# Reordering the mixer of a two-layer decoder trunk: attention ahead of the recurrent branch, a later softmax division, the convolution on GpSimd

## The chip, the cores and the metric

The kernel runs on one core of a Trainium2 chip. Its time is the device time of one execution in microseconds (us). The core has five instruction queues that run side by side and meet only at semaphores: TensorE (PE in the profile, its weight loads PEld), VectorE (DVE), ScalarE (ACT), GpSimd (POOL) and SyncE (SP), which here only issues DMAs. Every queue is in order: an instruction that waits holds up all behind it on its engine.

## The reference, cut to what matters

Two layers over 256 tokens of width 1024. Each layer first runs a mixer with two parallel branches, and then a feed-forward part: dense in layer 0, eight experts in layer 1.

```python
h = rmsnorm(x); z = h @ w_in                     # 1024 -> 512 + 512 + 256 + 128 + 32
x_lru, y_gate, c_q, c_kv, k_rope = split(z)
xc = causal_depthwise_conv(x_lru, conv_w, conv_b)          # 4 taps
r, i = sigmoid(xc @ wa + ba), sigmoid(xc @ wx + bx)        # 8 blocks of 64
a = exp(-8 * r * softplus(-lam)); u = sqrt(1 - a*a) * i * xc
hl = scan(a, u);  lru_out = hl * gelu(y_gate)
q  = rmsnorm(c_q) @ w_uq;  k_nope, v = split(rmsnorm(c_kv) @ w_ukv)
p  = softmax(causal((q_nope k_nope^T + rope(q) rope(k)^T) * scale))   # 8 heads
x  = x + concat(lru_out, p @ v) @ w_out
x  = x + ffn(rmsnorm(x))
```

## The kernel before, in words

**Weights.** They stream from HBM in chunks of 128 x 2048 float32 (fewer columns for some) into `raw`, a ring of seven. For precision each chunk is split in two: ACT copies it, rounded, into `w_hi` (helper `hi(first, c)`, L640), and DVE subtracts, `w_lo = raw - w_hi` (helper `lo`, L868). `w_hi` and `w_lo` are rings of three, so `hi` of a chunk waits until PE has used the chunk three before it (semaphore `used`). A product (helper `three`, L1250 to L1252) is three matmuls: high by low, low by high, high by high. In the mixer `sm_hi` and `sm_lo` hold the split latents of `q` and `kv`.

**Order.** Nothing is scheduled by a program: the order on each queue is the order of the code. The mixer uses 12 chunks. PE runs: the latent columns (chunks 0, 1), `x_lru` (2, 3), transposes of the latents, half of `y_gate` (4), the query product (5), gate product 0 (L1406, needs the convolution), the other half of `y_gate` (6), gate product 1, the key and value product (7), and then the heads.

**The heads.** A software pipeline of 11 iterations. In iteration i PE does `qk_turn(i)` (four transposes, L1434 and L1436), `scores(i-1)` (L1445, L1446), `p_turn(i-2)` (three transposes, L1455) and `values(i-3)` (L1464, L1465). Between them: ACT copies `qkT` (L752); DVE adds the mask and takes the row maximum into `mx` (`mask_max`, L1038), and scales it to `nmx` (L1041); ACT takes the exponential and the row sum (`exps`, L758); DVE takes the reciprocal (L1046) and scales `pr` (`normalise`, L1048); PE turns `pr`; ACT copies `pT` (L767); PE multiplies by `vv`, with the output already transposed for the next product.

**The recurrent branch.** DVE does the four convolution taps on `xl` (L961, L963) among the splits. ACT then does its tanh functions (L710, L716, L728) and a square root (L732) before the heads, and its exponentials (L742) and gelu's tanh (L736) inside them. DVE runs the scan (L991 to L1002) between heads. POOL has gelu's polynomial (L596 to L598), the gated input (L602, L603) and the split of the result (L610, L611).

**The end.** `out_product(0)` and `(1)` (the recurrent half of `w_out`) run in iterations 8 and 9, `(2)` and `(3)` (the heads) after them, each for both blocks of 128 tokens. DVE adds both blocks to the residual (L1079), the norm follows, and PE transposes the normed rows (L1335).

Of the kernel before, what the change touches and what calls it, by code (L numbers as in the profile page):

```python
# [47 lines left out]
def trunk(nc, x, positions, norm_mix, w_in, conv_w, conv_b, lru_wa, lru_ba, lru_wx, lru_bx,  # L48
# [23 lines left out]

    def ffn_order(units, lag):
# [20 lines left out]
    with ctx:  # L94
# [31 lines left out]
        qcat = xn[:, :, 0:N_HEADS * QK].rearrange("p b (h d) -> p b h d", h=N_HEADS)  # L126
        qkT = sb("qkT", [QK, 2, 2 * SEQ])
# [27 lines left out]
        rs = sb("rs", [P, 2, 2])  # L155
        ri = sb("ri", [P, 2, 2])
# [90 lines left out]
        queries_copied = sem("queries_copied")  # L247
        queries_ready = sem("queries_ready")
        keys_copied = sem("keys_copied")
        values_copied = sem("values_copied")  # L250

        conv_done = sem("conv_done")
        gates_summed = sem("gates_summed")
        input_gate_ready = sem("input_gate_ready")
        decay_ready = sem("decay_ready")
# [6 lines left out]
        lru_done = sem("lru_done")  # L262
        lru_split = sem("lru_split")
# [6 lines left out]
        probs_ready = sem("probs_ready")  # L270
        probs_turned = sem("probs_turned")
        probs_copied = sem("probs_copied")
        head_summed = sem("head_summed")
        heads_hi_made = sem("heads_hi_made")
# [70 lines left out]
        def mix_sources(l):  # L345

            win, wout = by_tile(w_in[l]), by_tile(w_out[l])
            for c0, wd, k in ((2 * LW, ZT, 0), (2 * LW, ZT, 4), (0, LW, 0), (0, LW, 4), (LW, LW, 0)):
                yield wd, 4, win[:, k:k + 4, c0:c0 + wd]
            yield N_HEADS * QK, QL // P, by_tile(w_uq[l])  # L350
            yield LW, 4, win[:, 4:8, LW:2 * LW]
            yield w_ukv.shape[2], KVL // P, by_tile(w_ukv[l])
            for k in range(0, KT, 2):
                yield D, 2, wout[:, k:k + 2, :]
# [136 lines left out]
        def _(sp):  # L491
# [40 lines left out]
            sp.wait_ge(gates_summed, 2)  # L532
# [24 lines left out]
        def _(pool):  # L557
# [23 lines left out]
            for l in range(DEPTH):  # L581
# [12 lines left out]

                pool.wait_ge(gate_branch_copied, l + 1)
# [4 lines left out]
                pool.wait_ge(input_gate_ready, l + 1)  # L600
                pool.wait_ge(conv_done, l + 1)
                step(pool.tensor_scalar(tb[:], tb[:], 1.0, 1.0, ALU.mult, ALU.add))  # L602
                pool.tensor_tensor(tb[:], tb[:], xc[:], ALU.mult).then_inc(gated_input_ready, 1)  # L603

# [4 lines left out]
                pool.wait_ge(lru_done, l + 1)  # L609
                step(pool.tensor_copy(act_hi[:, 0:LT, :], ts[:]))  # L610
                pool.tensor_tensor(act_lo[:, 0:LT, :], ts[:], act_hi[:, 0:LT, :].bitcast(F32), ALU.subtract).then_inc(lru_split, 1)  # L611
                if l == DEPTH - 1:

                    pool.dma_start(rw.rearrange("p (k e) -> p k e", k=KT), router_w[0].rearrange("(k p) e -> p k e", p=P)).then_inc(router_in, 16)
# [15 lines left out]
        def _(act):  # L630
# [29 lines left out]
            for l in range(DEPTH):  # L660
# [26 lines left out]
                hi(first, 4)  # L687

                act.wait_ge(used, first + 4)
                for j in range(2):  # L690
                    ins = act.activation(xl[:, 2 * j:2 * j + 2, CONV_W - 1:],
                                         bank[4 + j][:].rearrange("p (t n) -> p t n", t=2), ACT.Copy)
                ins.then_inc(conv_input_copied, 1)
# [7 lines left out]
                hi(first, 5, QL // P * N_HEADS * QK)  # L701
                hi(first, 6)
                hi(first, 7, KVL // P * w_ukv.shape[2])
                hi(first, 8)

                act.wait_ge(gates_summed, 2 * l + 1)
                act.wait_ge(lru_constants_ready, 1)
                for t in range(LT):
                    c = l * LT + t
                    ins = act.activation(ta[:, t, :], bank[t // 2][:, (t % 2) * SEQ:(t % 2 + 1) * SEQ], ACT.Tanh,  # L710
                                         scale=0.5, bias=lru_c[:, 1, c:c + 1])
                step(ins)

                for t in range(LT):
                    c = l * LT + t
                    ins = act.activation(tr[:, t, :], ta[:, t, :], ACT.Tanh, scale=lru_c[:, 0, c:c + 1],  # L716
                                         bias=lru_c[:, 0, c:c + 1])
                ins.then_inc(decay_ready, 1)

                act.wait_ge(used, first + 7)  # L720
                for j in range(2):
                    ins = act.activation(yg[:, 2 * j:2 * j + 2, :], bank[6 + j][:].rearrange("p (t n) -> p t n", t=2), ACT.Copy)
                ins.then_inc(gate_branch_copied, 1)

                act.wait_ge(gates_summed, 2 * l + 2)
                for t in range(LT):
                    c = l * LT + t
                    ins = act.activation(tb[:, t, :], bank[2 + t // 2][:, (t % 2) * SEQ:(t % 2 + 1) * SEQ], ACT.Tanh,  # L728
                                         scale=0.5, bias=lru_c[:, 2, c:c + 1])
                ins.then_inc(input_gate_ready, 1)  # L730
                act.wait_ge(decay_ready, l + 1)
                act.activation(ts[:], tr[:], ACT.Sqrt, scale=-1.0).then_inc(root_ready, 1)  # L732
# [41 lines left out]
                for i in range(N_HEADS + 3):  # L774
                    if i < N_HEADS:
                        qk_turn(i)
# [848 lines left out]
```

## Time and profile before

| | us |
|---|---|
| median of 3 runs | 979.45 (975.34 to 981.44) |
| span of the profiled execution | 972.9 |
| PE busy | 902.2 (93%) |
| DVE busy | 734.1 (75%) |
| ACT busy | 595.5 (61%) |
| POOL busy | 55.5 (6%) |

The span runs from the first to the last instruction of the profiled execution; the timed runs hold a little more around it. The mixer of layer 0 ends with the first transposes of the normed rows at 126.12, that of layer 1 at 434.68. The dense and expert parts fill most of what is left, with PE busy nearly all the time. In a row of a timeline the first number is the start, the second the time from start to end; ends of matmuls are modelled and overlap the next start, so the step from one start to the next is the better price.

### The profile page before, as it was taken

What the parts mean: (1) busy time and instruction counts of PE and PEld (TensorE: products, weight loads), DVE (VectorE), ACT (ScalarE), POOL (GpSimd) and SP (SyncE); (2) the same over time, 40 slices, a digit from 0 to 9 for tenths busy, and PEclk for the clock granted to TensorE, in tenths of its full rate; (3) what the DMA queues carried; (4) which work ended last, traced back from release to release, by engine and by line L of the source; (5) the groups of instructions that cost most, each with busy time, mean ns of one, the idle gap of its engine ahead of it and who ended that gap; (6) DMA issues with size and microseconds to landing.
All of it is one profiled execution on the core that took longest, in us unless ns stands there. A gap on an engine that the chain in (4) does not pass through costs nothing.

```text
span 972.9 us, 14021 instructions
## 1 busy us (share of the span) xinstructions
PE 902.2 (93%) x4913; PEld 765.8 (79%) x4913; DVE 734.1 (75%) x927; ACT 595.5 (61%) x684; POOL 55.5 (6%) x84
## 2 busy tenths in 40 slices
PE   4977989999999896886999999999999999999995
PEld 4964779999998795565888888888888888888884
DVE  4778455444544676666899999999999999999985
ACT  6475344344334546454877777777777877777773
POOL 1142000000000115200000000000000000000000
PEclk9997989999999998897999999999999999999998
DMA  9542345556553542251899999999999999999961
GB/s 315 212 147 67 110 155 183 173 193 195 175 164 117 189 127 91 67 173 44 290 363 353 345 358 336 359 343 348 351 344 350 352 343 353 339 354 356 340 242 43
DMA packets 174210, 237.34 MB, mean 244 GB/s; under 512 B 9830, under 2 KB 149196, under 8 KB 174172
## 3 DMA queue, kind: packets, MB, share of 16 engines
q1 hardware_dynamic: 173996, 236.27, 71.9%
q0 software_dynamic: 176, 0.56, 0.3%
q8 instruction: 24, 0.39, 0.2%
q14 instruction: 14, 0.11, 0.0%
HBM read 235.75 MB, written 1.05 MB: 243 GB/s over the span
## 4 chain that ended last, share of the span: by engine, by line
PE 86%; DVE 8%; ACT 3%; issue 2%; SPq 0%; DMA 0%; POOL 0%; POOLq 0%; ACTq 0%; DVEq 0%
PE bank L1250 26%; PE bank L1252 26%; PE bank L1251 26%; DVE w_lo L868 2%; PE bank L1551 2%; PE bank L1313 1%; PE bank L1562 1%; PE bank L1563 1%; DVE nmx L1041 1%; PE bank L1406 1%; PE bank L1464 1%; DVE pr L1038 1%; ACT w_hi L640 1%; DVE xs L1079 1%; DVE ts L998 0%
## 5 line engine op out<-in xcount | busy, mean ns | idle before, releaser
L868 DVE TENSOR_TENSOR w_lo<-raw,w_hi 128x2048 fp32r<-128x2048 f32 (+2 forms) x225 | 508.4, 2268 | 141.0 <-ACT w_hi L640 140.6
L640 ACT ACTIVATE w_hi<-raw 128x2048 fp32r<-128x2048 f32 (+2 forms) x225 | 426.1, 1900 | 153.3 <-PE bank L1252 151.1
L1250 PE MATMUL bank<-w_hi,act_lo 128*128 128x512 f32 (+1 forms) x544 | 214.0, 393 | 5.0 <-DVE act_lo L881 2.5
L1252 PE MATMUL bank<-w_hi,act_hi 128*128 128x512 f32 (+1 forms) x544 | 212.3, 390 | 0.0
L1251 PE MATMUL bank<-w_lo,act_hi 128*128 128x512 f32 (+1 forms) x544 | 212.1, 390 | 0.0
L1250 PE MATMUL bank<-w_hi,sm_lo 128*128 128x512 f32 (+1 forms) x336 | 136.3, 406 | 2.7 <-DVE w_lo L868 2.7
L1250 PE MATMUL bank<-act_hi,w_lo 128*128 128x256 f32 x480 | 137.5, 286 | 0.7 <-DVE act_lo L881 0.7
L1252 PE MATMUL bank<-act_hi,w_hi 128*128 128x256 f32 x480 | 136.7, 285 | 0.0
L1251 PE MATMUL bank<-act_lo,w_hi 128*128 128x256 f32 x480 | 136.7, 285 | 0.0
L1252 PE MATMUL bank<-w_hi,sm_hi 128*128 128x512 f32 (+1 forms) x336 | 130.8, 389 | 0.0
L1251 PE MATMUL bank<-w_lo,sm_hi 128*128 128x512 f32 (+1 forms) x336 | 130.0, 387 | 0.0
L1250 PEld LDWEIGHTS bank<-w_hi,act_lo 128*128 128x128 f32 x544 | 103.2, 190 | 29.1 <-issue 5.0
L1252 PEld LDWEIGHTS bank<-w_hi,act_hi 128*128 128x128 f32 x544 | 103.0, 189 | 20.6
L1251 PEld LDWEIGHTS bank<-w_lo,act_hi 128*128 128x128 f32 x544 | 103.1, 189 | 19.9
L1250 PEld LDWEIGHTS bank<-act_hi,w_lo 128*128 128x128 f32 x480 | 93.1, 194 | 1.7 <-issue 1.3
L1251 PEld LDWEIGHTS bank<-act_lo,w_hi 128*128 128x128 f32 x480 | 93.1, 194 | 0.4
L1252 PEld LDWEIGHTS bank<-act_hi,w_hi 128*128 128x128 f32 x480 | 93.0, 194 | 0.0
L1250 PEld LDWEIGHTS bank<-w_hi,sm_lo 128*128 128x128 f32 x336 | 63.6, 189 | 15.7 <-issue 4.3
L1252 PEld LDWEIGHTS bank<-w_hi,sm_hi 128*128 128x128 f32 x336 | 63.0, 188 | 13.8
L1251 PEld LDWEIGHTS bank<-w_lo,sm_hi 128*128 128x128 f32 x336 | 63.4, 189 | 10.8
L472 ACT ACTIVATE sm_hi<-bank 128x256 fp32r<-128x256 f32 x56 | 21.6, 386 | 52.9 <-PE bank L1313 52.9
L578 POOL TENSOR_SCALAR mean<-ssq 128x1 f32<-128x1 f32 x10 | 3.2, 319 | 789.8 <-ACT xn L646 789.8
(210 smaller groups left out, 758.6 us busy)
## 6 DMA issues: line engine op xcount, KB each, us to landing
raw<-in_expert_w_gate SPq DMA_DIRECT2D x112, 512.0 KB, 5.3
raw<-in_expert_w_up SPq DMA_DIRECT2D x112, 512.0 KB, 6.6
raw<-in_expert_w_down SPq DMA_DIRECT2D x112, 512.0 KB, 5.5
raw<-in_dense_w_gate SPq DMA_DIRECT2D x22, 512.0 KB, 3.9
raw<-in_dense_w_up SPq DMA_DIRECT2D x22, 512.0 KB, 5.0
raw<-in_dense_w_down SPq DMA_DIRECT2D x22, 512.0 KB, 4.3
raw<-in_w_in SPq DMA_DIRECT2D x16, 512.0 KB, 5.9
raw<-in_w_out SPq DMA_DIRECT2D x16, 512.0 KB, 4.8
```

The lines of the kernel that those rows point to most:

```text
L472: act.activation(sm_hi[:, s % SLOTS, 0, :], bank[6 + s % 2][:, 0:FW], ACT.Copy).then_inc(hidden_hi_made, 1)
L640: act.activation(w_hi[:, split_slot(first, c), 0:width], raw[:, raw_slot(first, c), 0:width], ACT.Copy).then_inc(hi_made, 1)
L868: dve.tensor_tensor(w_lo[:, s, 0:width], raw[:, raw_slot(first, c), 0:width], w_hi[:, s, 0:width].bitcast(F32), ALU.subtract).then_inc(lo_ ...
L1038: ins = dve.tensor_tensor_reduce(pr[:, h % 2, c0:c1], bank[2 + h % 2][:, c0:c1], mask[:, c0:c1], 1.0, -3e38, ALU.add, ALU.max, mx[:, h % 2 ...
L1041: dve.tensor_scalar(nmx[:, h % 2, :], mx[:, h % 2, :], -SCALE, None, ALU.mult).then_inc(scores_masked, 1)
L1079: ins = dve.tensor_tensor(xs[:, b, 512 * j:512 * j + 512], xs[:, b, 512 * j:512 * j + 512], bank[2 * b + j][:], ALU.add)
L1250: pe.matmul(o, a_l, b_h, start=start, stop=False, **k)
L1251: pe.matmul(o, a_h, b_l, start=False, stop=False, **k)
L1252: return pe.matmul(o, a_h, b_h, start=False, stop=stop, **k)
L1313: ins = pe.transpose(bank[6 + s % 2][:, j * P:(j + 1) * P], h[:, j, :], ident[:])
L1406: ins = pe.matmul(bank[2 * w + t // 2][:, (t % 2) * SEQ:(t % 2 + 1) * SEQ], gate_bd[:, w, t, :], xc[:, t, :], start=True, stop=True)
L1551: ins = pe.matmul(bank[kt // 4][:, (kt % 4) * P:(kt % 4 + 1) * P], xg[k][:, b, f], s[:, b, :], start=(k == 0 and b == 0 and kt % 4 == 0), ...
```

## The change

It touches the mixer of both layers alone.

1. The order of chunks: queries are chunk 4, keys and values 5, `y_gate` 6 and 7, and `w_out` comes with the heads' rows first (`OUT_TILES`).
2. The heads start after the first half of `y_gate`. The second half runs in iterations 0 and 1 (half each), and the gate products are cut in four (two tiles each, all through bank 5), one at the end of iterations 2 to 5. Each waits until ACT has read the one before.
3. `mask_max` multiplies by `-SCALE` and takes the minimum, so `nmx` comes out of it directly. `normalise` is gone: `pr` goes unnormalised into PE, `values` is turned round (`pT` stationary, 64 columns of `vv` moving, three matmuls), and `heads_norm` divides the output of four heads at once; four transposes (`heads_turn`) then bring it into the layout of the product.
4. The copy of `qkT` moves from ACT to DVE. Half of the query, key and value copies moves from DVE to ACT.
5. The convolution moves to POOL: 16 `tensor_scalar` of 256 columns and three `tensor_tensor` of 1024.
6. Tanh, exponentials and gelu stand between the heads on ACT; the square root after them. The scan stands after all heads on DVE, and ACT and DVE split its result, not POOL.
7. `out_product` takes the heads' chunks first, chunk 8 in pieces in iterations 8 to 10; the last two chunks run block by block, so `used` of chunk 10 comes in block 1.

```diff
@@ GpSimd
+                pool.wait_ge(conv_input_copied, l + 1)
+                for j, tap in enumerate((ta, gg, ts, xc)):
+                    for t in range(LT):
+                        src = xl[:, t, j:j + SEQ]
...
+                            ins = pool.tensor_scalar(tap[:, t, :], src, params[:, w:w + 1], None, ALU.mult)
+                step(ins)
+                pool.tensor_tensor(xc[:], xc[:], ts[:], ALU.add)
+                step(pool.tensor_tensor(gg[:], gg[:], ta[:], ALU.add))
+                pool.tensor_tensor(xc[:], xc[:], gg[:], ALU.add).then_inc(conv_done, 1)
@@ ScalarE, heads
+                for i in range(N_HEADS + 2):
+                    if i == N_HEADS:
+                        o_split(0)
                     if 1 <= i <= N_HEADS:
                         exps(i - 1)
+                    if 3 <= i <= 6:
+                        gate((i - 3) // 2, (i - 3) % 2)
+                    if i >= 2:
+                        p_turn(i - 2)
+                    if i == 2:
+                        gate_branch()
+                        hi(first, 9)
+                    if i == 4:
+                        decay(0)
+                    if i == 5:
                         gelu()
                     if i == 6:
+                        hi(first, 10)
+                    if i == 7:
+                        decay(1)
+                root(0)
+                root(1)
                 o_split(1)
@@ VectorE
-                        ins = dve.tensor_tensor_reduce(pr[:, h % 2, c0:c1], bank[2 + h % 2][:, c0:c1], mask[:, c0:c1], 1.0, -3e38,
-                                                       ALU.add, ALU.max, mx[:, h % 2, j:j + 1])
-                    step(ins)
-                    dve.tensor_scalar(nmx[:, h % 2, :], mx[:, h % 2, :], -SCALE, None, ALU.mult).then_inc(scores_masked, 1)
+                        ins = dve.tensor_tensor_reduce(pr[:, h % 2, c0:c1], bank[2 + h % 2][:, c0:c1], mask[:, c0:c1], -SCALE, 3e38,
+                                                       ALU.add, ALU.min, nmx[:, h % 2, j:j + 1])
+                    ins.then_inc(scores_masked, 1)
@@ TensorE, heads
                     if 1 <= i <= N_HEADS:
                         scores(i - 1)
+                    if i < 2:
+                        wide_tiles(7, 1, 6, (2 * i, 2 * i + 1))
+                    if i == 2:
+                        pe.wait_ge(conv_done, l + 1)
...
                     if 2 <= i <= N_HEADS + 1:
                         p_turn(i - 2)
+                    if i == 3:
+                        pe.wait_ge(gate_branch_copied, l + 1)
                     if i >= 3:
                         values(i - 3)
+                    if 2 <= i <= 5:
+                        gate_product((i - 2) // 2, i % 2)
```

POOL before, from the spread of the rope key on: gelu's polynomial follows it at once.

```order
L592 COPY kcat<-kr 128x8x32 [waits rope_key_ready]
L592 COPY kcat<-kr 128x8x32
L596 TENSOR_TENSOR gg<-yg 128x1024 [waits gate_branch_copied]
L597 TENSOR_SCALAR gg<-gg 128x1024 [waits pool_step]
L598 TENSOR_TENSOR gg<-gg,yg 128x1024 [waits pool_step]
```

POOL in the changed kernel, at the same place (`xl` is the copied `x_lru`, `xc` the convolution's result).

```order
L604 COPY kcat<-kr 128x8x32
L616 TENSOR_SCALAR ta<-xl,params 128x256 [waits conv_input_copied]
L616 TENSOR_SCALAR ta<-xl,params 128x256 x3
L616 TENSOR_SCALAR gg<-xl,params 128x256 x4
L616 TENSOR_SCALAR ts<-xl,params 128x256 x4
L614 TENSOR_SCALAR xc<-xl,params 128x256 x4
L618 TENSOR_TENSOR xc<-xc,ts 128x1024 [waits pool_step]
L619 TENSOR_TENSOR gg<-gg,ta 128x1024
L620 TENSOR_TENSOR xc<-xc,gg 128x1024 [waits pool_step]
L623 TENSOR_TENSOR gg<-yg 128x1024 [waits gate_branch_copied]
```

Nineteen instructions that read SBUF now stand on POOL, released by ACT's copy of `x_lru`.

DVE in the changed kernel, from the split of the query chunk to the first half of the rope on the queries (the same six rope instructions follow for the second block).

```order
L908 TENSOR_TENSOR w_lo<-raw,w_hi 128x1536 [waits hi_made]
L997 SCALAR_TENSOR_TENSOR sm_lo<-bank,params,sm_hi 128x256 [waits latents_hi_made]
L997 SCALAR_TENSOR_TENSOR sm_lo<-bank,params,sm_hi 128x256 x2
L908 TENSOR_TENSOR w_lo<-raw,w_hi 128x1024 [waits hi_made]
L908 TENSOR_TENSOR w_lo<-raw,w_hi 128x2048 [waits hi_made]
L1006 COPY xn<-bank 128x384 [waits used]
L1006 COPY xn<-bank 128x384
L936 TENSOR_TENSOR pr<-xn,trig 128x8x16 [waits first_queries_copied]
L937 TENSOR_TENSOR pr<-xn,trig 128x8x16
L936 TENSOR_TENSOR pr<-xn,trig 128x8x16
L937 TENSOR_TENSOR pr<-xn,trig 128x8x16
L939 TENSOR_TENSOR xn<-pr 128x8x16 [waits vector_step]
```

The convolution is gone from between the splits, and the rope comes earlier, in the time in which POOL has the convolution.

PE before, one iteration of the heads (i = 4).

```order
L1434 MATMUL bank<-ident,xn 96x128 [waits qk_copied]
L1434 MATMUL bank<-ident,xn 96x128
L1436 MATMUL bank<-ident,kcat 96x128 x2
L1445 MATMUL bank<-qkT 128x128 [waits scores_masked,qk_copied]
L1446 MATMUL bank<-qkT 128x256
L1455 MATMUL bank<-ident,pr 128x128 [waits probs_copied,probs_ready]
L1455 MATMUL bank<-ident,pr 128x128 x2
L1464 MATMUL bank<-pT,vv 64x256 [waits probs_copied]
L1465 MATMUL bank<-pT,vv 64x128
```

PE in the changed kernel, the same iteration.

```order
L1460 MATMUL bank<-ident,xn 96x128 [waits qk_copied]
L1460 MATMUL bank<-ident,xn 96x128
L1462 MATMUL bank<-ident,kcat 96x128 x2
L1471 MATMUL bank<-qkT 128x128 [waits scores_masked,qk_copied]
L1472 MATMUL bank<-qkT 128x256
L1481 MATMUL bank<-ident,pr 128x128 [waits probs_copied,exps_ready]
L1481 MATMUL bank<-ident,pr 128x128 x2
L1488 MATMUL bank<-vv,pT 128x64 [waits probs_copied]
L1489 MATMUL bank<-vv,pT 128x64
L1490 MATMUL bank<-vv,pT 128x64
L1451 MATMUL bank<-xc,gate_bd 128x256 [waits gates_read]
L1451 MATMUL bank<-xc,gate_bd 128x256
```

The turn of `pr` waits for the exponentials and no longer for a division, and a gate product that waits for ACT stands at the end.

## Rows read from the trace of the kernel before

**Rows 1.** Busy time in stretches of layer 0's heads; start:end, length, busy by engine, PEclk.
```profile
70.00:80.00 10.00, 7.08 (x26) 4.71 (x25) 6.84 (x17) 6.00 (x16) 3.55 (x2) 0.50 0.61 194
80.00:91.70 11.70, 10.15 (x58) 6.48 (x56) 10.89 (x35) 7.33 (x19) 3.55 (x2) 0.99 0.00 0
```

**Rows 2.** PE's timeline of layer 0, products before the heads; start, us, idle before in brackets.
```profile
45.62 0.41 PE L1250 MATMUL bank<-w_hi,sm_lo 128*128 128x384 f32 x1 [0.96 <-DVE w_lo L868]
...
49.89 1.89 PE L1406 MATMUL bank<-xc,gate_bd 128*128 128x256 f32 x8
51.43 0.47 PE L1250 MATMUL bank<-act_hi,w_lo 128*128 128x256 f32 x1
...
58.90 0.58 PE L1250 MATMUL bank<-w_hi,sm_lo 128*128 128x512 f32 x1
...
63.72 0.39 PE L1434 MATMUL bank<-ident,xn 128*96 128x128 f32 x2 [1.71 <-DVE kcat L1027]
```

**Rows 3.** PE's timeline inside one iteration of the heads.
```profile
83.84 0.65 PE L1464 MATMUL bank<-pT,vv 128*64 128x256 f32 x2
...
84.64 0.42 PE L1434 MATMUL bank<-ident,xn 128*96 128x128 f32 x2
...
85.11 0.39 PE L1445 MATMUL bank<-qkT 96*128 96x128 f32 x2
...
86.08 0.55 PE L1455 MATMUL bank<-ident,pr 128*128 128x128 f32 x3
```

**Rows 4.** PE by line, 44 to 131 us: xcount, busy, mean ns, idle before, releaser.
```profile
L1455 PE MATMUL bank<-ident,pr 128*128 128x128 f32 x24 | 5.2, 336 | 9.1 <-DVE pr L1048 8.9
```

**Rows 5.** DVE by line, the same stretch and columns.
```profile
L868 DVE TENSOR_TENSOR w_lo<-raw,w_hi 128x2048 fp32r<-128x2048 f32 x7 | 15.9, 2288 | 10.4 <-ACT w_hi L640 10.4
L1038 DVE CUSTOM_DVE_ANT_0 pr<-bank,mask 128x256 f32<-128x256 f32 x8 | 3.3, 417 | 0.0
L896 DVE TENSOR_TENSOR pr<-xn,trig 128x128 f32<-128x128 f32 x4 | 1.2, 290 | 0.1
```

**Rows 6.** ACT by line, the same stretch and columns.
```profile
L640 ACT ACTIVATE w_hi<-raw 128x2048 fp32r<-128x2048 f32 x7 | 13.3, 1917 | 5.9 <-PE bank L1252 5.9
L752 ACT ACTIVATE qkT<-bank 96x512 f32<-96x512 f32 x8 | 4.6, 582 | 2.5 <-PE bank L1436 2.5
L758 ACT ACTIVATE pr<-pr,nmx 128x256 f32<-128x256 f32 x8 | 3.9, 493 | 0.0
```

**Rows 7.** Timelines of DVE and POOL where they overlap in layer 0.
```profile
32.67 2.28 DVE L868 TENSOR_TENSOR w_lo<-raw,w_hi 128x2048 fp32r<-128x2048 f32 x1
32.82 2.74 POOL L592 COPY kcat<-kr 128x256 f32<-128x256 f32 x2 [2.86 <-DVE kr L900]
73.21 2.34 POOL L607 TENSOR_TENSOR gg<-gg,yg 128x1024 f32<-128x1024 f32 x1
73.49 2.40 DVE L1048 TENSOR_SCALAR pr<-pr,ri 128x128 f32<-128x128 f32 x2
```

**Rows 8.** POOL's line L592 over the span: ns min/median/max, first and last start.
```profile
L592 POOL COPY kcat<-kr x4: 397/1396/2393, 32.8 to 344.5; 128x256 f32<-128x256 f32 x4
```

**Rows 9.** POOL by line over the span: xcount, busy, mean ns, idle before.
```profile
L598 POOL TENSOR_TENSOR gg<-gg,yg 128x1024 f32<-128x1024 f32 x2 | 4.7, 2356 | 0.2
L602 POOL TENSOR_SCALAR tb<-tb 128x1024 f32<-128x1024 f32 x2 | 2.1, 1048 | 0.0
```

**Rows 10.** The end of the mixer in the timelines: ACT, DVE and PE of layer 0, PE of layer 1.
```profile
117.74 1.92 ACT L640 ACTIVATE w_hi<-raw 128x2048 fp32r<-128x2048 f32 x1 [1.52 <-PE bank L1252]
...
121.90 2.50 DVE L1079 TENSOR_TENSOR xs<-xs,bank 128x512 f32<-128x512 f32 x4
...
126.12 1.09 PE L1335 MATMUL bank<-ident,xn 128*128 128x128 f32 x8 [3.04 <-DVE xn L874]
...
434.68 0.92 PE L1335 MATMUL bank<-ident,xn 128*128 128x128 f32 x5 [3.06 <-DVE xn L874]
```

**Rows 11.** PE's timeline: first matmul of the second output product, and what follows it.
```profile
105.42 0.50 PE L1250 MATMUL bank<-w_hi,act_lo 128*128 128x512 f32 x1
...
111.11 0.43 PE L1464 MATMUL bank<-pT,vv 128*64 128x256 f32 x1
```

More of the change, by code:

```diff
@@ L686, in _ @@
                 ins.then_inc(latent_squares_summed, 1)
[L687 to L693, printed above, removed]
+                hi(first, 4, QL // P * N_HEADS * QK)
                 act.wait_ge(latents_turned, l + 1)
@@ L700, in _ @@
                 ins.then_inc(latents_hi_made, 1)
-                hi(first, 5, QL // P * N_HEADS * QK)
-                hi(first, 6)
-                hi(first, 7, KVL // P * w_ukv.shape[2])
+                hi(first, 5, KVL // P * w_ukv.shape[2])
+                act.wait_ge(used, first + 4)
+                for j in range(2):
+                    ins = act.activation(xl[:, 2 * j:2 * j + 2, CONV_W - 1:],
+                                         bank[4 + j][:].rearrange("p (t n) -> p t n", t=2), ACT.Copy)
@@ L718, in _ @@
[L718 to L729, printed above, removed]
@@ L1070, in _ @@
-                lo(first, 11)
+                later = slice(1, SEQ)
+                dve.wait_ge(a_ready, 2 * l + 2)
+                dve.wait_ge(gated_input_ready, l + 1)
+                step(dve.scalar_tensor_tensor(out=tb[:, :, later], in0=ta[:, :, later], scalar=1.0, in1=tb[:, :, later],
+                                              op0=ALU.add, op1=ALU.mult))
+                heads_norm(1)
+                dve.wait_ge(root_ready, 2 * l + 2)
+                step(dve.tensor_tensor(tb[:, :, later], tb[:, :, later], ts[:, :, later], ALU.mult))
@@ new lines, in _ @@
+                o_split(1)
+                for k in range(2):
+                    for t in (2 * k, 2 * k + 1):
+                        ins = dve.tensor_tensor_scan(ts[:, t, :], ta[:, t, :], tb[:, t, :], 0.0, ALU.mult, ALU.add)
+                    step(ins)
+                    if k == 0:
+                        dve.wait_ge(gelu_ready, l + 1)
+                    half = slice(2 * k, 2 * k + 2)
+                    dve.scalar_tensor_tensor(out=ts[:, half, :], in0=ts[:, half, :], scalar=0.25, in1=gg[:, half, :],
+                                             op0=ALU.mult, op1=ALU.mult).then_inc(lru_done, 1)
@@ L1071, in _ @@
+                for k in range(2):
+                    half = slice(2 * k, 2 * k + 2)
+                    dve.wait_ge(lru_hi_made, 2 * l + k + 1)
+                    dve.tensor_tensor(act_lo[:, half, :], ts[:, half, :], act_hi[:, half, :].bitcast(F32), ALU.subtract).then_inc(lru_split, 1)
+                    if k == 0:
+                        lo(first, 11)
                 f0 = EXPERT0 if l else FIRST["dense", 0]
@@ new lines, in _ @@
+                s = chunk(first, 5)
+                for j in range(2):
+                    for b in range(NB):
+                        m = slice(b * P, (b + 1) * P)
+                        n = slice(j * 512, (j + 1) * 512)
+                        ins = three(bank[2 + 2 * j + b][:], c_hi[:, QT, m], c_lo[:, QT, m], w_hi[:, s, n], w_lo[:, s, n],
+                                    start=True, stop=True)
+                ins.then_inc(used, 1)
+                pe.wait_ge(second_queries_copied, l + 1)
@@ new lines, in out_product @@
+                def out_product(c, b, kks=(0, 1)):
+                    s = split_slot(first, 8 + c)
+                    for kk in kks:
+                        kt = OUT_TILES[c] + kk
+                        for j in range(2):
+                            m, n = slice(b * P, (b + 1) * P), slice(kk * D + 512 * j, kk * D + 512 * (j + 1))
+                            ins = three(bank[2 * b + j][:], act_hi[:, kt, m], act_lo[:, kt, m], w_hi[:, s, n], w_lo[:, s, n],
+                                        start=(c == 0 and kk == 0), stop=(c == 3 and kk == 1))
+                    return ins
```

393 lines of the change are left out of this document (191 added, 202 removed).

## The prediction

> **What bounds the kernel now.** I read the busy table first: PE is busy 93% of the span, so outside the mixers there is little to win. The change touches the mixers alone, so I went through the timelines of PE, ACT, DVE and POOL from 26 to 131 us and put each PE gap to what released it. Layer 1 shows the same gaps 309 us later: its norm is reached at 434.68 where layer 0 has 126.12, and PE stands 3.06 there for 3.04 [rows 10]. So I work out layer 0 and double it.
>
> Before the heads PE waits 0.96 for the split of the query chunk and 1.71 for the keys [rows 2]. In the heads it is bound by a loop over the engines: it stood 9.1 us before turning `pr`, 8.9 of it for DVE's `normalise` [rows 4]. That loop costs twice, since the granted clock is 0.50, that is 1.2 GHz, through the whole stretch from 70 to 80 us, and 0.99 in the next [rows 1]. At the end PE waits 3.04 for residual and norm [rows 10].
>
> **The change part by part.** I count from T, the moment at which PE can begin the heads. Before it began at 63.72. Out of the way go the two waits (0.96 + 1.71), two gate products of 51.43 - 49.89 = 1.54 each, and one half of `y_gate`, 58.90 - 1.54 - 51.43 = 5.93 [rows 2]. So T = 63.72 - 2.67 - 3.08 - 5.93 = 52.0. Products and waits are priced apart: the products come back among the heads.
>
> *Does DVE keep up with T?* The product of `x_lru` ends at 45.62 - 0.96 - 5.93 = 38.7 [rows 2], ACT's copy of it about 1.1 later, at 39.9 (two copies of 512 columns, by the `qkT` row of that width 0.58 each [rows 6]). ACT then splits chunk 6 in 1.9 [rows 6], DVE in 2.3 [rows 5], to 44.1. DVE copies the queries of block 0 (about 1.0) to 45.1, does 12 rope instructions of 0.29 that overlap a little, about 0.25 apart [rows 5], to 48.1, copies keys and values (about 1.4), to 49.5, and splits chunk 7, to 51.8. Undisturbed, DVE is just in time.
>
> *Heads at full clock.* PE's slots from start to start are: `values` 0.80, `qk_turn` 0.47, `scores` and its wait 0.97 (0.5 of it work), `p_turn` about 0.48 [rows 3]. The turned `values` moves 3 x 64 columns for 384; between the old slot and nothing I take 0.45. On ACT `exps` takes about 0.95 (0.49 and the shorter one beside it, with two reads of the sums) and a weight split 1.9 [rows 6]; a gate's two tanh of 256 columns are taken as 0.8, by the 0.49 of that width. On DVE the `qkT` copy is taken as 0.6, as on ACT, and `mask_max` as 0.65 (0.42 and its shorter half) [rows 5]. Iterations then end at:
> - 0 and 1: two turns, one `scores`, 5.93 of product: T + 7.4.
> - 2: 2.2 of PE work, T + 9.6.
> - 3: the second gate product waits for ACT, whose queue holds `exps`, a `pT` copy, `gate_branch` (1.1), a split (1.9), `exps`, then the tanh: T + 16.1, PE idle 3.1 of it.
> - 4 and 5: the loop `qk_turn` 0.47, `scores` 0.83, `mask_max` 0.65, `exps` 0.98, tanh 0.8, gate product 0.77, handovers 0.1: 4.6 each, T + 25.3.
> - 6 to 8: PE work 6, waits behind `decay`, a split and `o_split(0)` on ACT: the first output product starts at T + 35.9.
> - 9, 10 and the second turn of heads: T + 43.5; `o_split(1)` 1.5: T + 45.0.
> - 36 + 36 matmuls of output products. 24 take 111.11 - 105.42 = 5.69 [rows 11], so three chunks 17.1: PE ends at T + 62.1 = 114.1.
>
> Before, PE ended at 126.12 - 3.04 = 123.1 [rows 10]. So at full clock this is **-9.0** a layer: `normalise` off the loop, products in old gaps, but gate waits and ACT's queue as new ones.
>
> *The end.* Before, the second feed-forward chunk was split at 117.74 [rows 10], and the residual adds began at 121.90, 1.2 before PE's end. Now `used` of chunk 10 comes 12 matmuls (2.9) before the end; then come ACT's 1.9 and DVE's 2.3, and on DVE the adds stand behind that split. They begin 1.3 after PE's end. The norm's chain waits for the first block's adds, which were done at 123.15 before, so it is 1.3 + 1.25 - 0.05 = **+2.5** late. The loads for this are no bound: seven `raw` slots, and the gate weights' wait in SP's queue, now for four gate products, opens about 25 us before the first of these chunks is split.
>
> *The clock.* At 0.50 the slots of PE double. Before, the stretch with the gaps for DVE and ACT ran at it, and the one behind it, almost without gaps, did not [rows 1]. The gaps after T + 12 (3.1) and before T + 35.9 (about 2.3) make stretches like the first. Iterations 4 and 5 have 0.47 + 0.83 + 0.77 = 2.07 of PE's slots on the loop, which would double, 4.1; the first 12 matmuls of an output product another 2.9. At most 7.0, at least 0 (the clock never falls); I take three quarters, **+5.2**, since one such stretch is sure and the other likely. Before pays such costs too, but they lie inside its 123.1.
>
> *The port.* The convolution leaves DVE, where it cost about 6.5 of which PE saw 0.96. On POOL it costs 16 small pieces and three adds. An add is 2.36 [rows 9]. A piece of 256 columns is bounded by 0.2 (next to nothing) and 1.05, the same operation on 1024 [rows 9]; I take 0.4, as a copy of 256 columns takes when alone [rows 8]. Sum 6.4 + 7.1 = 13.5. What does it run beside? When DVE splits a chunk (two inputs in SBUF), POOL stands still: two copies issued at 32.82 end at 32.82 + 2.74 = 35.56, which is 0.6 after DVE's split ended, 32.67 + 2.28 = 34.95 [rows 7]; alone one takes 0.397, blocked 2.393 [rows 8]. The other way round POOL's product, begun at 73.21, held DVE's two `tensor_scalar`, issued at 73.49, until it ended at 73.21 + 2.34 = 75.55; they took 2.40 and were done at 75.89 [rows 7]. No row shows POOL holding a DVE instruction with two SBUF inputs; rope and splits are of that kind. Since the first row shows that both want the same port, I take it as held too, and let them alternate, since the one that waits has asked first. The price is then: 5 pieces before the split of chunk 6, 3 under the copies from PSUM, 8 alternating with 8 rope instructions (5.2, to 50.3), three adds with a rope instruction after each (to 57.9). Copies to 59.4, split of chunk 7 to 61.7. PE starts its half of `y_gate` at 61.7 and not at 52.5: **+9.2**. What follows such a gap I take to start at 1.2 GHz, like the stretch at 70 [rows 1]; its first 24 matmuls are 2.96, and would be 5.9: I take **+2.4**. Bounds: at least 1.3 (POOL gets in only where DVE waits for itself: three pieces, with one before the split), at most 13 (pieces of 1.05).
>
> This is where a rule speaks against the change. The Trainium skill (SBUF — State Buffer, Who interferes with whom) says that a DVE instruction with two SBUF inputs and a GpSimd instruction that reads SBUF contend for one port, and that whoever comes first keeps it to its end. By that rule the term is the one above; without it the term would be nil. The trace agrees in the three cases that it holds (34.95, 75.55, 2.393).
>
> **Sum a layer:** -9.0 + 2.5 + 5.2 + 9.2 + 2.4 = +10.3, twice: +20.6. The profiled execution would go from a span of 972.9 to 993.5. The median of 979.45 is 6.5 above that span, taken as the same for both: **1000**.
>
> **The rivals.**
> 1. *DVE keeps the port* (or POOL is served last). Rope's instructions follow each other without a gap, so POOL could starve until it waits no more; no row speaks for or against. -9.0 + 2.5 + 5.2 + 1.3 = 0 a layer, 980. Own range 972 to 988.
> 2. *Faster: no hold, and the clock stays at 2.4 GHz.* The place is the rope between 45 and 48 us. If POOL does not hold two-input instructions there and the gap of 3.1 does not lower the clock, the layer has -9.0 + 2.5 = -6.5, both -13: 966. It decides at a port and clock cost below 1.6 a layer (-9.8, the 1%). For it: in sum PE stands idle in the heads hardly more than before, and no row shows the hold of such an instruction. Against it: the lower clock over gaps of this size [rows 1], and the hold in every case that can be seen [rows 7, 8].
> 3. *The convolution itself is late.* If a piece takes 1 us and POOL always yields, the convolution needs 16 + 7.1 of port and waits for 2.3 + 3 + 2.3 of DVE's: `conv_done` at 70.6. PE wants it in iteration 2, at T + 8 = 60, and would wait 10.6: -9.0 + 2.5 + 5.2 + 10.6 + 2.4 = +11.7, twice: 1003. In the profile PE would wait for POOL and not for DVE.
>
> **How the numbers follow.** Forecast 0.52 (990 to 1008), rival 1 0.22, rival 2 0.19, rival 3 0.07. A measurement of this kernel tells about 1% from no change, 9.8 us. Slower: forecast and rival 3 less their low ends, 0.55. Within 1%: rival 1 and those ends, 0.26. Faster: rival 2, 0.19. The range leaves out the lower part of rival 2 and the top of the forecast: 968 to 1008.
>
> **What would show it.** Port: rope instructions of DVE (L936 to L940) lasting 0.6 to 2.6 in place of 0.29, three of them behind POOL's adds, and PE idle for 7 or more before L1460's first. Wrong if they last 0.29 and `queries_ready` comes by 49. Gate waits: PE idle before L1451 in iterations 3 to 5, about 3, 1.8 and 1.8, released by ACT. `normalise`: no wait before L1481 but for `pT`'s copies. Clock: PEclk 0.50 after the gap before the heads. The end: first residual add after PE's last matmul, PE idle 5.5 there. The prediction as a whole is wrong if POOL and DVE overlap freely, since all of the loss is there.

## The result and the profile after

The changed kernel took 985.94 us (983.65 to 987.62, 4 runs), against 977.39 (974.17 to 981.44, 4 runs) for the kernel before: ratio 1.0087, 95% interval 1.0059 to 1.0115. The forecast was 1000 with a range of 968 to 1008. The time lies in the range and moved the way that was forecast, but the change is 8.5 us where 20.6 were forecast. The page of the changed kernel's profile:

```profile
span 985.4 us, 14084 instructions
PE 903.9 (92%) x4961; PEld 778.0 (79%) x4961; DVE 714.3 (72%) x851; ACT 593.9 (60%) x686; POOL 99.3 (10%) x118
```

PE's timeline of the changed kernel (start, duration, in brackets the idle time before and what ended it) shows where the mixer stands and waits. The last line is layer 1's.

```profile
52.18 0.38 PE L1460 MATMUL bank<-ident,xn 128*96 128x128 f32 x2
...
67.50 0.90 PE L1481 MATMUL bank<-ident,pr 128*128 128x128 f32 x3 [6.54 <-POOL xc L620]
...
74.38 1.66 PE L1451 MATMUL bank<-xc,gate_bd 128*128 128x256 f32 x4 [1.53 <-ACT ta L749]
...
80.64 1.13 PE L1451 MATMUL bank<-xc,gate_bd 128*128 128x256 f32 x4 [1.43 <-ACT ta L749]
...
85.34 1.13 PE L1451 MATMUL bank<-xc,gate_bd 128*128 128x256 f32 x4 [1.53 <-ACT tb L749]
...
97.16 0.47 PE L1277 MATMUL bank<-w_hi,act_lo 128*128 128x512 f32 x1 [2.18 <-DVE act_lo L1058]
...
106.58 0.47 PE L1277 MATMUL bank<-w_hi,act_lo 128*128 128x512 f32 x1 [1.57 <-DVE act_lo L1058]
...
128.95 3.67 PE L1362 MATMUL bank<-ident,xn 128*128 128x128 f32 x16 [5.77 <-DVE xn L914]
...
380.24 0.90 PE L1481 MATMUL bank<-ident,pr 128*128 128x128 f32 x3 [6.54 <-POOL xc L620]
```

The heads start at 52.18, 11.5 us earlier than before [rows 2], and no wait stands ahead of them. The division is gone from the wait before `pr`'s turn, 8.9 in [rows 4]. But PE stops for 6.54 in iteration 2, in both layers, for the end of the convolution on POOL. The norm waits 5.77 where [rows 10] has 3.04. POOL's timeline shows the convolution:

```profile
40.90 5.71 POOL L616 TENSOR_SCALAR ta<-xl,params 128x256 f32<-128x256 f32 x4 [5.31 <-ACT xl L723]
46.59 4.19 POOL L616 TENSOR_SCALAR gg<-xl,params 128x256 f32<-128x256 f32 x4
50.76 5.42 POOL L616 TENSOR_SCALAR ts<-xl,params 128x256 f32<-128x256 f32 x4
56.18 2.15 POOL L614 TENSOR_SCALAR xc<-xl,params 128x256 f32<-128x256 f32 x4
58.42 2.38 POOL L618 TENSOR_TENSOR xc<-xc,ts 128x1024 f32<-128x1024 f32 x1
60.76 2.35 POOL L619 TENSOR_TENSOR gg<-gg,ta 128x1024 f32<-128x1024 f32 x1
63.18 4.26 POOL L620 TENSOR_TENSOR xc<-xc,gg 128x1024 f32<-128x1024 f32 x1
```

It lasts from 40.90 to 67.44, 26.5 us. The single pieces, by line (ns min/median/max):

```profile
L616 POOL TENSOR_SCALAR ta<-xl,params x8: 917/926/2997, 40.9 to 358.4; 128x256 f32<-128x256 f32 x8
L616 POOL TENSOR_SCALAR ts<-xl,params x8: 917/918/2725, 50.8 to 368.0; 128x256 f32<-128x256 f32 x8
```

A piece of L616 (one operator) takes 0.917 where DVE does not slow it, one of L614 (two operators) 2.15 / 4 = 0.54. Twelve of the first, four of the second and three adds of 2.35 are 20.2. The other 6.3 are time in which DVE held POOL up: 2.1 and 1.8 beside the splits of chunks 6 and 7 (the maxima 2.997 and 2.725 of the pieces), about 0.5 beside rope (four pieces in 4.19), and 1.9 in the last add. DVE in the same time, from rope's third instruction on, and its split of chunk 8:

```profile
46.42 0.28 DVE L936 TENSOR_TENSOR pr<-xn,trig 128x128 f32<-128x128 f32 x1
46.62 0.28 DVE L937 TENSOR_TENSOR pr<-xn,trig 128x128 f32<-128x128 f32 x1
46.94 0.37 DVE L939 TENSOR_TENSOR xn<-pr 128x128 f32<-128x128 f32 x1
47.23 0.28 DVE L940 TENSOR_TENSOR xn<-pr 128x128 f32<-128x128 f32 x1
...
61.56 3.69 DVE L908 TENSOR_TENSOR w_lo<-raw,w_hi 128x2048 fp32r<-128x2048 f32 x1
```

Rope's twelve instructions took 3.29 from first start to last end and not the 12.8 of my working (45.1 to 57.9). POOL's pieces hold DVE by 0.2 at most. The adds hold it fully: the split issued at 61.56 waits for the add that ends at 63.11 and lasts 3.69, where such a split alone takes 2.28; the add issued at 63.18 waits for the split's end at 65.25.

Granted clock from the heads' first instruction to PE's last output matmul, in both layers (columns as in [rows 1]); first the kernel before, then the changed one:

```profile
63.72:123.08 59.36, 49.05 (x216) 35.40 (x216) 37.39 (x85) 29.38 (x61) 11.16 (x7) 0.86 0.41 136
373.19:431.62 58.43, 47.69 (x216) 34.30 (x216) 37.54 (x85) 29.37 (x61) 13.91 (x13) 0.88 0.25 77
```

```profile
52.18:123.18 71.00, 54.23 (x306) 45.88 (x304) 34.62 (x65) 35.26 (x72) 27.19 (x18) 0.93 0.37 122
364.91:439.40 74.49, 58.13 (x306) 48.71 (x304) 34.75 (x65) 35.25 (x72) 30.11 (x24) 0.89 0.30 93
```

The stretch is 71.0 and 74.5 long; my working had 62.1 at full clock. The waits of the two layers agree within 0.3 each, and PE's busy time differs by 3.9 at 0.93 and 0.89 of the clock. Finer stretches of layer 0 show where the clock was low:

```profile
67.50:71.70 4.20, 4.20 (x15) 3.62 (x16) 0.69 (x1) 3.26 (x4) 1.71 (x1) 0.53 0.01 4
74.40:77.90 3.50, 3.50 (x12) 2.83 (x13) 0.69 (x1) 0.30 (x1) 1.05 (x1) 0.56 0.00 0
97.00:123.00 26.00, 24.27 (x115) 19.97 (x115) 16.05 (x19) 10.96 (x13) 0.00 (x0) 1.00 0.71 239
```

It was near 1.2 GHz behind the wait of 6.54 and behind the first gate wait, and at 2.4 GHz behind the wait of 2.18.

### The profile page after: what moved, and what is told of

It reads as the page before. It is cut to its first block, busy times and chain, and to the rows that moved or that the text cites. A ratio compares the mean times of both kernels' runs of the same rounds, so it can differ in the third digit from the quotient of the medians.

```text
span 985.4 us, 14084 instructions
## 1 busy us (share of the span) xinstructions
PE 903.9 (92%) x4961; PEld 778.0 (79%) x4961; DVE 714.3 (72%) x851; ACT 593.9 (60%) x686; POOL 99.3 (10%) x118
## 3 DMA queue, kind: packets, MB, share of 16 engines
HBM read 235.75 MB, written 1.05 MB: 240 GB/s over the span
## 4 chain that ended last, share of the span: by engine, by line
PE 84%; POOL 6%; DVE 4%; ACT 4%; issue 1%; SPq 0%; DMA 0%; POOLq 0%; ACTq 0%; DVEq 0%
PE bank L1277 25%; PE bank L1279 25%; PE bank L1278 25%; PE bank L1605 2%; PE bank L1340 1%; PE bank L1451 1%; POOL ta L616 1%; POOL ts L616 1%; DVE w_lo L908 1%; POOL xc L620 1%; ACT pr L788 1%; POOL gg L616 1%; ACT w_hi L664 1%; PE bank L1616 1%; PE bank L1617 1%
## 5 line engine op out<-in xcount | busy, mean ns | idle before, releaser
L1277 PE MATMUL bank<-w_hi,act_lo 128*128 128x512 f32 (+1 forms) x544 | 215.7, 397 | 12.3 <-DVE act_lo L1058 7.5
L1278 PEld LDWEIGHTS bank<-w_lo,sm_hi 128*128 128x128 f32 x336 | 63.4, 189 | 10.8
```

Of the source, the lines that this page charges most:

```text
L1277: pe.matmul(o, a_l, b_h, start=start, stop=False, **k)
L1278: pe.matmul(o, a_h, b_l, start=False, stop=False, **k)
```

## The experiments

Medians are of the runs of one kernel; the ratio is to the kernel before, measured in the same session, with its 95% interval.

**The convolution back on DVE** (`e_conv_vector`). The edit, beside the loss of the part on POOL:

```diff
+                    if i == 0:
+                        dve.wait_ge(conv_input_copied, l + 1)
+                        conv(3)
+                        conv(2)
+                    if i == 1:
+                        conv(1)
+                        conv(0)
```

> The changed kernel with one part undone: the four convolution taps are back on DVE in their old form (16 instructions), two taps behind the first copy of qkT and two behind the first mask_max; POOL has no convolution. Theory A (the convolution comes late on POOL, and that is what the change lost): the wait of 6.54 before L1481 in iteration 2 goes, nothing takes its place but at most 1 us for DVE, the granted clock behind it stays high; 7 to 9 us a layer, 968 to 973 where the changed kernel has 986. Theory B (the end of the mixer is bound by something else, DVE's and ACT's chain to the output products): the first output product moves by less than 3 us, 980 or more. Of the port: if POOL's pieces held rope on DVE, the twelve rope instructions, 3.29 us from first start to last end in the changed kernel, take 3.0 or less here; if they did not, the same 3.2 to 3.3.

Measured 975.52, ratio 0.9982 (0.9962 to 1.0001). The wait in iteration 2 is 0.42. The gain is 10.4 us, 5.2 a layer, less than the 7 to 9 expected: the wait before the first gate product of ACT's tanh is now 2.51 where it was 1.53, which gives 1.0 back, and the transposes behind it run slowly (two of L1470 last 0.62 for 0.38), where I had expected the clock to stay high. The first output product starts at 91.68 for 97.16, so theory B, under 3 us, falls. Rope lasts 2.89 (47.44 to 50.33), so the pieces had cost it 0.4.

**Two operators per piece** (`e_two_operators`).

```diff
-                            ins = pool.tensor_scalar(tap[:, t, :], src, params[:, w:w + 1], None, ALU.mult)
+                            ins = pool.tensor_scalar(tap[:, t, :], src, params[:, w:w + 1], 0.0, ALU.mult, ALU.add)
```

> The changed kernel, but the twelve one-operator tensor_scalar pieces of the convolution on POOL (x times w) get a second operator (plus 0.0), like the four pieces of the last tap, which took 0.54 in place of 0.92. Theory A with the form as the cause: each piece 0.54, so 12 x 0.38 = 4.6 less on POOL, the wait in iteration 2 falls from 6.54 to about 2, and with some of the clock 4 to 6 a layer: 974 to 978. If the 0.92 comes of the place of the data (the shift of the source in xl) or of the engines beside it: pieces stay at 0.92, 986. Theory B: pieces get short but the time stays above 982.

Measured 975.19, ratio 0.9986 (0.9971 to 1.0002). The pieces of this kernel, by line, then rope's last instruction and POOL's three adds:

```profile
L616 POOL TENSOR_SCALAR ta<-xl,params x8: 478/482/489, 39.2 to 349.8; 128x256 f32<-128x256 f32 x8
L616 POOL TENSOR_SCALAR ts<-xl,params x8: 623/626/630, 45.1 to 356.1; 128x256 f32<-128x256 f32 x8
```

```profile
47.57 0.28 DVE L940 TENSOR_TENSOR xn<-pr 128x128 f32<-128x128 f32 x1
...
51.93 2.40 POOL L618 TENSOR_TENSOR xc<-xc,ts 128x1024 f32<-128x1024 f32 x1
54.30 2.40 POOL L619 TENSOR_TENSOR gg<-gg,ta 128x1024 f32<-128x1024 f32 x1
56.78 2.39 POOL L620 TENSOR_TENSOR xc<-xc,gg 128x1024 f32<-128x1024 f32 x1
```

0.48 alone, 0.63 beside rope, for 0.917: the form was the cause, not the shifted source. The convolution ends at 59.2, ahead of PE's need, and the wait is gone. It costs what `e_conv_vector` costs: POOL was a good place for the convolution but for this form. The expectation of a wait of 2 left was too high by the split of chunk 8, which no longer meets the last add.

**Another pair of buffers in the last add** (`e_last_add`).

```diff
-                step(pool.tensor_tensor(gg[:], gg[:], ta[:], ALU.add))
-                pool.tensor_tensor(xc[:], xc[:], gg[:], ALU.add).then_inc(conv_done, 1)
+                step(pool.tensor_tensor(ta[:], gg[:], ta[:], ALU.add))
+                pool.tensor_tensor(xc[:], xc[:], ta[:], ALU.add).then_inc(conv_done, 1)
```

> The changed kernel, but the sum of the first two taps goes into ta and not gg, so the last add reads xc and ta in place of xc and gg. That add took 4.26 in both layers where every other add of this size took 2.35. If the pair of buffers is the cause: 2.35, the wait in iteration 2 falls by 1.9 to 4.6, the time by 1.9 to 2.5 a layer, 981 to 982. If its place in the queue is the cause (the instruction behind two waits, or a fetch of instructions): 4.26 again, 986.

Measured 985.85, ratio 1.0097 (1.0063 to 1.013): the add took 4.27. Buffers are out. I had not yet seen the split on DVE beside it; the next run puts it to the test.

**Chunk 8 split later** (`e_chunk8_later`).

```diff
-                    if i == 2:
+                    if i == 3:
                         lo(first, 8)
```

> The changed kernel, but DVE splits chunk 8 (two inputs in SBUF, 2048 columns) in iteration 3 and not in iteration 2. In the changed kernel this split began at 61.56, while POOL's second add held until 63.11, and took 3.69 where the same split takes 2.28; the last add, issued at 63.18, took 4.26 where the same add takes 2.35. If the two take turns at the port: the last add takes 2.35 here, PE's wait in iteration 2 is 4.6 in place of 6.54, and the time falls by 1.9 to 3 a layer, 980 to 982. If the 4.26 has another cause (its waits, a fetch of instructions): 4.26 and 986 again.

Measured 979.71, ratio 1.0016 (0.999 to 1.0042). POOL and PE of this kernel:

```profile
60.34 2.34 POOL L619 TENSOR_TENSOR gg<-gg,ta 128x1024 f32<-128x1024 f32 x1
62.76 2.34 POOL L620 TENSOR_TENSOR xc<-xc,gg 128x1024 f32<-128x1024 f32 x1
```

```profile
65.15 0.89 PE L1481 MATMUL bank<-ident,pr 128*128 128x128 f32 x3 [4.66 <-POOL xc L620]
```

The last add is 2.34, the wait 4.66, as taking turns at the port has it: one instruction moved on another engine gives 1.9 a layer in this wait. The time fell by 6.2, 3.1 a layer; what the other 1.2 are was not looked into.

**Adds on POOL beside rope** (`e_port_adds`), on `e_conv_vector`. This puts two-input instructions of POOL beside rope, as the forecast had its three adds.

```diff
+                pool.wait_ge(conv_input_copied, l + 1)
+                for _k in range(7):
+                    step(pool.tensor_tensor(gg[:], xl[:, :, 0:SEQ], xl[:, :, CONV_W - 1:], ALU.mult))
```

> The kernel of e_conv_vector with seven idle-making tensor_tensor of 128x1024 (two inputs in SBUF, one after the other, result never used) on POOL from the copy of x_lru on, where the changed kernel has the convolution's pieces; the result is right. They run beside DVE's split of chunk 6 and its twelve rope instructions, which took 2.89 from first start to last end with POOL idle, 3.29 beside one-operator pieces and 3.66 beside two-operator pieces. If a POOL add holds the port to its end and the two take turns, as the prediction had it: rope instructions of up to 2.6, the twelve last 12 or more, the heads start 8 or more later and the time is above 985. If DVE keeps the port or is held for less than a microsecond in all: the twelve last under 4.5, the adds on POOL last 4 and more, and the time stays near 975.

Measured 993.75 in two runs, ratio 1.0166 (1.0102 to 1.0229), 18.2 more than `e_conv_vector`. DVE's timeline of this kernel, inside rope:

```profile
47.27 1.99 DVE L924 TENSOR_TENSOR pr<-xn,trig 128x128 f32<-128x128 f32 x1
49.18 0.28 DVE L925 TENSOR_TENSOR pr<-xn,trig 128x128 f32<-128x128 f32 x1
49.49 1.87 DVE L927 TENSOR_TENSOR xn<-pr 128x128 f32<-128x128 f32 x1
51.29 0.28 DVE L928 TENSOR_TENSOR xn<-pr 128x128 f32<-128x128 f32 x1
51.60 1.87 DVE L924 TENSOR_TENSOR pr<-xn,trig 128x128 f32<-128x128 f32 x1
```

Every second rope instruction waits for an add to its end, and the twelve last 11.7 (46.20 to 57.88), a little under the 12 expected. PE stood 6.65 before the heads' first transposes and 1.09 before the product behind them. So the mechanism of my forecast exists for POOL instructions with two inputs: 9.1 a layer, where the forecast's term had 9.2 and 2.4 of clock, 11.6. That the two are near each other is in part luck, since seven adds stand here for sixteen pieces and three adds there. The one-input pieces of the changed kernel do not cause it.

**The division put back** (`e_division_back`), on `e_two_operators`: reciprocal and two `tensor_scalar` on `pr` per head on DVE, awaited by `p_turn`.

> The kernel of e_two_operators, and in it the division of pr by the row sum put back on DVE ahead of the turn of pr (a reciprocal and two tensor_scalar per head; PE's turn of pr waits for it). The division behind the value product stays too, so the output is divided twice. If the late division is what the change gains in the heads (9.1 us of waits for it before the change): PE waits again before L1481, 5 to 9 us a layer in sum, 985 to 993 where e_two_operators has 975.2. Rival: the gain is that products fill PE's waits, and the gate waits on ACT would hide the division too: less than 2 us a layer, under 979.

Measured 983.37, ratio 1.0059 (1.0035 to 1.0083): 8.2 more, 4.1 a layer. PE's timeline of this kernel:

```profile
68.59 0.90 PE L1491 MATMUL bank<-ident,pr 128*128 128x128 f32 x3 [3.08 <-DVE pr L1050]
71.48 2.07 PE L1461 MATMUL bank<-xc,gate_bd 128*128 128x256 f32 x4 [0.81 <-ACT ta L750]
```

Both had a part of it. The wait returns where no product covers it, 3.08, while the gate wait after it shrinks from 2.51 to 0.81. The late division is worth at most 4.1 a layer and not 5 to 9: this kernel also keeps the division behind the value product, and with DVE's longer queue PE's wait before the first output product grew from 2.18 to 3.37.

**The gates ahead of the exponentials** (`e_gate_ahead`), on `e_two_operators`.

```diff
+                    if 3 <= i <= 6:
+                        gate((i - 3) // 2, (i - 3) % 2)
                     if 1 <= i <= N_HEADS:
                         exps(i - 1)
-                    if 3 <= i <= 6:
-                        gate((i - 3) // 2, (i - 3) % 2)
```

> The kernel of e_two_operators, with one order changed on ACT: in iterations 3 to 6 the gate's tanh stand ahead of the exponentials of that iteration and not behind them. PE waited 2.51, 1.53 and 1.53 before the gate products there. If this wait is a loop of the order alone (scores, mask_max, exps, tanh, gate product): the last two go to under 0.2 and the first to 1.7 or less, 3.5 to 4.5 a layer, 966 to 969. Rival: PE then waits for the exponentials, which come 0.8 later, before L1481, and nothing is won: 974 to 977.

Measured 960.55, ratio 0.9833 (0.9784 to 0.9883): 14.6 less, 7.3 a layer, twice the expectation. PE's waits, then the stretch from the heads' first instruction to the last output matmul in layer 0, of this kernel:

```profile
66.70 1.28 PE L1451 MATMUL bank<-xc,gate_bd 128*128 128x256 f32 x4 [1.65 <-ACT ta L749]
...
75.07 1.13 PE L1451 MATMUL bank<-xc,gate_bd 128*128 128x256 f32 x4 [0.58 <-ACT tb L749]
...
79.56 0.52 PE L1481 MATMUL bank<-ident,pr 128*128 128x128 f32 x3 [0.22 <-ACT pT L797]
```

```profile
51.91:111.96 60.05, 52.48 (x306) 44.50 (x304) 33.27 (x65) 34.93 (x72) 20.56 (x11) 0.97 0.45 145
```

and of `e_two_operators`:

```profile
50.49:117.97 67.48, 55.59 (x306) 46.73 (x304) 33.38 (x65) 35.05 (x72) 20.62 (x11) 0.92 0.40 129
```

67.48 - 60.05 = 7.4. PE's busy time falls by 3.1 at a clock of 0.97 for 0.92; the other 4.3 are waits. Layer 1 gives the same (67.48 - 59.95, of it 3.2 busy time). I had counted only the waits. Of the gate waits the first is 1.65, as expected, the second is gone and the third is 0.58, not under 0.2. The rival's wait before L1481 is 0.22, so it falls.

**The second feed-forward chunk split later.** `e_split_late` is on the changed kernel, `e_split_last` on `e_two_operators`. The first:

```diff
                 lo(f0, 0)
-                lo(f0, 1)
                 dve.wait_ge(first_block_summed, 2 * l + 1)
...
                 norm(2 * l + 1)
+                lo(f0, 1)
```

> The changed kernel, but DVE splits the second feed-forward chunk behind the residual adds and the norm, not ahead of them. PE stood 5.77 before the transposes of the norm (3.04 before the change). If that split (2.3) is what stands in the way, as the prediction had it: 3.0 to 3.6 there, 2.2 to 2.7 less a layer, 980.5 to 982. If the adds wait for PE anyway: no change, 986. A cost of it would show as a wait for w_lo of that chunk in the feed-forward part, at most 1 us.

> The kernel of e_two_operators, with DVE's split of the second feed-forward chunk behind the residual adds, the norm and the splits of the normed input (in e_split_late it stood ahead of those splits, and PE, which had waited 5.77 and 1.08 in layer 1, waited 2.11, 1.07 and 3.52 there). Expected: 2 to 3 us less from PE's last output matmul to the next product in both layers, 970 to 972 against 975.2. Rival: the chunk then comes late for its product in layer 0, a wait for w_lo of 1 to 3 there, and 973 to 975.

Measured 982.82, ratio 1.0057 (1.0034 to 1.0079), for the first, 3.1 less than the changed kernel where I had 4 to 5.5; and 969.91, ratio 0.9906 (0.9877 to 0.9934), for the second, 5.3 less than its base. PE's timeline in layer 1, first `e_split_late`, then `e_split_last`:

```profile
440.17 1.09 PE L1362 MATMUL bank<-ident,xn 128*128 128x128 f32 x8 [2.11 <-DVE xn L914]
442.33 1.97 PE L1362 MATMUL bank<-ident,xn 128*128 128x128 f32 x8 [1.07 <-DVE xn L914]
447.81 0.37 PE L1277 MATMUL bank<-act_hi,sm_lo 128*8 128x256 f32 x1 [3.52 <-DVE act_lo L921]
```

```profile
426.04 1.11 PE L1363 MATMUL bank<-ident,xn 128*128 128x128 f32 x8 [2.11 <-DVE xn L914]
428.20 1.97 PE L1363 MATMUL bank<-ident,xn 128*128 128x128 f32 x8 [1.05 <-DVE xn L914]
431.48 0.37 PE L1278 MATMUL bank<-act_hi,sm_lo 128*8 128x256 f32 x1 [1.31 <-DVE act_lo L921]
```

In layer 1 the first placement only moved the wait past the norm, to the splits of the normed input (3.52, where the changed kernel waits 1.08); in layer 0 PE's waits from the norm to the next product fell from 6.42 to 4.29. The second placement leaves 1.31 there in layer 1, 4.47 for the three waits together, where its base has 5.77 and 1.09.

**All together** (`e_all_three`; `e_all_four` with `decay(1)` moved from ACT's iteration 7 to 8; `e_vector_all` the same with the convolution on DVE).

> The kernels of e_two_operators, e_gate_ahead and e_split_last in one. Alone the second step gave 14.6 and the third 5.3. If they lie in different places of the mixer, as their waits do: 975.2 - 14.6 - 5.3 = 955, 953 to 957. If part of the 14.6 was TensorE's clock after the last gaps, which the third step changes too: 957 to 961.

> The kernel of e_all_three with ACT's decay(1) one iteration later, behind o_split(0) and the exponentials of the last head. PE waits 2.18 before the first output product, for the split of the heads' output that stands behind decay(1) (2.2) on ACT. If ACT's queue is that wait: it goes to under 0.5, 1.5 to 4 less than e_all_three. Rival: the scan behind it on DVE gets its decay later and lru_split comes late for chunk 10: a new wait there, no gain or up to 3 more.

> As e_all_four, but with the convolution back on DVE as in e_conv_vector and not as two-operator pieces on POOL. In e_conv_vector and e_two_operators the two placements gave the same time (975.5 and 975.2). If neither has the convolution on PE's path here: within 2 us of e_all_four. If DVE's 6.5 of convolution now delays mask_max in iterations 1 and 2: 2 to 5 more.

Measured 955.52, ratio 0.9772 (0.9734 to 0.9809); 949.03, ratio 0.9711 (0.9672 to 0.9749); and 950.05, ratio 0.9718 (0.968 to 0.9756). The steps add up. In `e_all_four` the wait of 2.18 before the first output product is gone in both layers, and no new one came before the output products, for 6.5 us in all, more than the 4 that I gave it: PE's busy time fell from 896.4 to 888.7 as well. This is the fastest version, 2.9% below the kernel before. The place of the convolution does not matter here, once its pieces have two operators.

## Why the prediction was wrong in size

- **T.** Forecast 52.0, measured 52.18. Right, also that the products ahead of it run without a gap. That it fits to 0.2 is luck: from the mixer's first product (17.28 before, 16.50 now) to the heads it is 46.4 before and 35.7 now, 10.8 less for 11.7, and 12.3 less in `e_two_operators` (16.35 to 50.49).
- **The port.** This is the step that failed: "I take it as held too, and let them alternate", +9.2 with +2.4 of clock behind it, 11.6 a layer. For pieces with one input it was wrong. They held DVE by 0.4 in all, and `queries_ready` came at 49.2, where the forecast's working has 57.9 and its sign of being wrong was 49. The larger part of the 9.2 were the three adds (7.1), which the working put between rope's last instructions. They do hold DVE, but rope, not held by the pieces, was over before they came: at 49.17, with the first add at 58.42. In `e_two_operators`, with pieces of 0.48, near the 0.4 assumed, it was over at 47.85 and the first add came at 51.93. Alternation came only between adds and the split of chunk 8, and made the convolution 1.9 later. Of the three cases that the prediction counted for the rule, the one that ends at 75.55 [rows 7] is none: the DVE instructions held there have one SBUF input. The Trainium skill (SBUF — State Buffer, Who interferes with whom) says that whoever comes first keeps the shared port for the whole instruction; `e_port_adds` and the adds here agree (1.87 to 1.99, 4.26), the one-input pieces do not (0.92 long, DVE held by at most 0.2), and there the measurement decides.
- **The price of a piece.** 0.4, taken from a copy; measured 0.92, near the upper bound of 1.05, and 0.48 with a second operator. The row behind that bound, 1.05 for 1024 columns, is an instruction with two operators.
- **Rival 3** was what happened: "The convolution itself is late", PE waiting for POOL in iteration 2. Its 10.6 was too high for 6.54: its pieces of 1.0 were 0.92 and 0.54, which is 2.8 of it, and its 7.6 of waits for DVE were 6.3, since POOL did not wait through all of rope but met a split in the last add. I had given it 0.07. By comparison with `e_two_operators` the lateness with all behind it costs (985.94 - 975.19) / 2 = 5.4 a layer, for the 11.6 of the forecast's term: 12.4 us of the error.
- **The rest of the sum.** -9.0 + 2.5 + 5.2 = -1.3 a layer. `e_two_operators`, which has no lateness left, stands at 975.19 to 977.57, -1.2 a layer. Its stretch of 67.5 is the working's 62.1 + 5.2. That the single terms are as well sized is not shown: the gate waits were 1.53, 1.43 and 1.53 in iterations 3 to 5 for 3.1, 1.8 and 1.8 (2.51, 1.53 and 1.34 in `e_two_operators`), and others stood at `pT` (1.19 and 0.81).
- **The end.** +2.5 forecast; PE's wait 5.77 for 3.04, +2.7. Right, as was its cause: `e_split_last` gave 2.7 a layer.
- **The clock.** Of the two slow stretches that the +5.2 stands for, the one at the gate waits came (0.56), the one behind the wait before the output products did not in layer 0 (1.00); another came behind the 6.54 (0.53). The layers also differ, 0.93 and 0.89 for nearly the same waits. So the mechanism is as forecast, and the size of this term is not shown.
- **The base.** The forecast stands on 979.45, the median of three runs; with a fourth it is 977.39. These 2.1 and the 12.4 are the error of 14.1, but for 0.4. I also took 6.5 between span and time; the changed kernel's profiled execution has a span of 985.4 and a time of 987.18, 1.8. The profiled execution before was thus one of the shorter ones, which moved nothing here, since the difference was added to the median.

## What to carry to other kernels

When work moves to GpSimd, price it by the very form it has there, operator count included, add up its whole length to the point where it is needed, and only then ask what it does to the other engines. Here two-input instructions on GpSimd and VectorE waited for each other in full: look for each pair of them that can meet, since moving one of the two can cost nothing, as with the split of chunk 8. A loop over engines is broken by what each queue does first: put what another engine waits for ahead of what nobody yet needs, and look at TensorE's granted clock behind a gap too: in `e_gate_ahead` closing 4.3 us of waits gave 7.4.

## What had not been expected of the hardware

- `tensor_scalar` on POOL with one operator and a scalar per partition took 0.917 for 128x256 float32, with a second operator (+ 0.0) 0.479.
- POOL's one-input pieces and DVE's two-input rope passed each other nearly freely: 2.89 for twelve alone, 3.29 beside one-operator pieces, 3.66 beside two-operator ones. Beside two-input adds it was 11.7. The other way round a one-input piece did wait for a two-input split, up to 2.997 for 0.917. What of an instruction holds the port was not measured.
- With nearly the same waits in both layers of one execution, PE's busy time from the heads to the last output product was 54.2 in one and 58.1 in the other. Closing 4.3 of waits in `e_gate_ahead` gave 3.1 on top.
